# Moving the past-key scores of a decode step to other places in VectorE's and GpSimd's order inside a stick-breaking attention loop

## The diff under test

In VectorE's list the first group of units moves from between the absolute values (L699) and the softplus (L705) to behind the softplus, and that group has two units instead of one. The second group, now of one unit instead of two, no longer waits for GpSimd's mask on the log weights (`s_tm`). In GpSimd's list the fetches that follow the first group move from ahead of the softplus masks to behind them. The number of units, products, reductions and fetches stays as it was.

```diff
             def units_in(n, part):
 
-                lo, hi = (3 * n, 3 * n + 1) if part == 0 else (3 * n + 1, 3 * n + 3)
+                lo, hi = (3 * n, 3 * n + 2) if part == 0 else (3 * n + 2, 3 * n + 3)
                 return [u for u in range(lo, hi) if u < len(units)]
...
@@ VectorE
                         dve.wait_ge(s_zev, 2 * n + h + 1)
                         nc.vector.scalar_tensor_tensor(out=w[:, h, :], in0=z[:, h, :], scalar=-1.0, in1=z[:, h, :],
                                                        op0=ALU.mult, op1=ALU.min).then_inc(s_abs, 1)
-                    for u in units_in(n, 0):
-                        past_scores(u)
                     for h in range(2):
                         dve.wait_ge(s_log, 2 * n + h + 1)
                         nc.vector.scalar_tensor_tensor(out=spl[:, h, :], in0=z[:, h, :], scalar=0.0, in1=w[:, h, :],
...
                         nc.vector.scalar_tensor_tensor(out=sps[:, :], in0=zw, scalar=0.0, in1=ws[:, :], op0=ALU.max,
                                                        op1=ALU.add).then_inc(s_so, 1)
+                    for u in units_in(n, 0):
+                        past_scores(u)
                     for h in range(2):
                         dve.wait_ge(s_c, 2 * n + h + 1)
                         nc.vector.tensor_tensor(w[:, h, :], z[:, h, :], ps[:, 1536 * h:1536 * h + NZ],
...
                         nc.vector.tensor_tensor(ws[:, :], zw, bank(7)[:, 0:256], ALU.subtract).then_inc(s_lw, 1)
-                    dve.wait_ge(s_tm, 2 * n + 2)
                     for u in units_in(n, 1):
                         past_scores(u)
...
@@ GpSimd
                 for n in range(NPAIR):
-                    next_keys(units_in(n, 0))
                     for h in range(2):
                         pool.wait_ge(s_sp, 2 * n + h + 1)
...
                         nc.gpsimd.tensor_tensor(U[:, h, 256:384], S[:, 768:896], U[:, h, 0:128],
                                                 ALU.add).then_inc(s_spm, 1)
+                    next_keys(units_in(n, 0))
                     for h in range(2):
                         pool.wait_ge(s_t, 2 * n + h + 1)
```

## The computation

```python
def sb_attend(q, k, v, q_pos, k_pos, bias):
    z = jnp.einsum('bqhe,bkhe->bhqk', q, k).astype(jnp.float32) * (HEAD_DIM ** -0.5)
    z = z + bias.astype(jnp.float32)[None, :, None, None]
    mask = k_pos[None, :] < q_pos[:, None]
    log_beta = jax.nn.log_sigmoid(z)
    log_rest = jnp.where(mask, jax.nn.log_sigmoid(-z), 0.0)
    tail = lax.cumsum(log_rest, axis=3, reverse=True) - log_rest
    a = jnp.where(mask, jnp.exp(log_beta + tail), 0.0)
    return jnp.einsum('bhqk,bkhe->bqhe', a.astype(v.dtype), v)
...
        # prompt: q, k, v of the 512 new tokens
        o_p = sb_prompt(qkv[:, :, 0], qkv[:, :, 1], qkv[:, :, 2], sb_bias[i])
...
        # decode: the past keys come from the paged cache
        past = cache_kv_a[i][page_table].reshape(db, past_len, 2, N_HEADS_A, HEAD_DIM)
        k_all = jnp.concatenate([past[:, :, 0], qkv_s[:, :, 1]], axis=1)
        v_all = jnp.concatenate([past[:, :, 1], qkv_s[:, :, 2]], axis=1)
        o_s = sb_attend(qkv_s[:, :, 0], k_all, v_all, pos_s, jnp.arange(past_len + t), sb_bias[i])
```

## Baseline

| what | value |
|---|---|
| time, median of 3 runs | 1743.15 us (1742.74 to 1751.7) |
| the profiled execution | 1751.7 us |
| its span | 1749.8 us |
| PE busy | 1470.8 us (84%) |
| DVE busy | 605.3 us (35%) |
| ACT busy | 449.4 us (26%) |
| POOL busy | 470.8 us (27%) |
| 150 to 200 us: PE, DVE, POOL busy | 48.98, 27.04, 20.54 us of 50 |
| 150 to 200 us: granted TensorE clock | 1.00 |

### Profiler output for the unedited kernel

How to read it: one execution, slowest core, us unless ns; L and a number is a source line. 1 busy time by engine, 2 the same in 40 slices (tenths; PEclk the granted TensorE clock), 3 DMA queues, 4 the chain that set the end, 5 groups by cost and what they waited for, 6 DMA issues and landing times. The chain is left out here.

```text
span 1749.8 us, 21728 instructions
## 1 busy us (share of the span) xinstructions
PE 1470.8 (84%) x8250; PEld 1066.5 (61%) x8250; DVE 605.3 (35%) x917; ACT 449.4 (26%) x959; POOL 470.8 (27%) x522
## 2 busy tenths in 40 slices
PE   5999999597699988479998998998876986999882
PEld 4677777344566655267877887877763344666451
DVE  1355443312311111241336336336345724111113
ACT  2334433301122121131332433332420011222110
POOL 3233434200011101116664555555500000111100
PEclk9999999797599999879999999998757966999997
DMA  7744323402799999542221221200306247999994
GB/s 267 277 132 134 121 61 101 166 0 89 277 415 420 420 420 421 195 129 79 68 63 43 68 63 43 69 31 7 135 13 179 71 156 289 415 420 420 421 407 168
DMA packets 148834, 335.72 MB, mean 192 GB/s; under 512 B 51832, under 2 KB 101464, under 8 KB 124064
## 3 DMA queue, kind: packets, MB, share of 16 engines
q1 hardware_dynamic: 133760, 296.73, 45.3%
q0 software_dynamic: 13824, 33.84, 5.3%
q10 hardware_dynamic: 1184, 4.26, 0.6%
HBM read 312.74 MB, written 38.55 MB: 201 GB/s over the span
## 5 line engine op out<-in xcount | busy, mean ns | idle before, releaser
L918 PE MATMUL ps<-wg,oT 128*64 128x256 f32 x1024 | 236.7, 385 | 18.7 <-DMA wd<-in_w_down 17.2
L918 PE MATMUL ps<-wu,oT 128*64 128x256 f32 x1024 | 237.0, 385 | 0.0
L918 PEld LDWEIGHTS ps<-wg,oT 128*64 128x64 f32 x1024 | 139.8, 139 | 71.3 <-DMA wd<-in_w_down 26.2
L1544 PE MATMUL ps<-xqT_b,wB 128*128 128x260 f32 x768 | 180.8, 391 | 0.0
L455 PE MATMUL ps<-xnT_a,wA 128*128 128x260 f32 (+1 forms) x768 | 171.0, 382 | 2.4 <-DMA wA<-in_w_qkv_a 1.4
L918 PEld LDWEIGHTS ps<-wu,oT 128*64 128x64 f32 x1024 | 139.7, 139 | 38.6 <-issue 17.4
L455 PEld LDWEIGHTS ps<-xnT_a,wA 128*128 128x128 f32 x768 | 144.6, 190 | 26.3 <-issue 3.9
L1544 PEld LDWEIGHTS ps<-xqT_b,wB 128*128 128x128 f32 x768 | 145.5, 194 | 22.9 <-issue 1.0
L936 PE MATMUL ps<-wd,hT 128*64 128x512 f32 x512 | 124.0, 601 | 30.4 <-DVE hT L947 30.4
L1309 POOL DMA_INDIRECT y_rows<-ysb,idx x32 | 32.1, 1004 | 434.2 <-DVE ysb L953 434.2
L944 DVE TENSOR_TENSOR h<-sg,ps 64x256 f32<-64x256 f32 x64 | 26.4, 413 | 236.1 <-ACT sg L941 236.1
(11 more groups left out here) (263 smaller groups left out, 2355.1 us busy)
## 6 DMA issues: line engine op xcount, KB each, us to landing
wg<-in_w_gate SPq DMA_DIRECT2D x64, 1024.0 KB, 17.1
wu<-in_w_up SPq DMA_DIRECT2D x64, 1024.0 KB, 19.7
wd<-in_w_down SPq DMA_DIRECT2D x64, 1024.0 KB, 21.3
wA<-in_w_qkv_a SPq DMA_DIRECT2D x24, 512.0 KB, 4.9
wB<-in_w_q_b SPq DMA_DIRECT2D x12, 1024.0 KB, 8.0
wB<-in_w_kv_b SPq DMA_DIRECT2D x24, 256.0 KB, 3.9
o_rows<-ost SPq DMA_DIRECT2D x8, 528.0 KB, 4.9
ost<-o_rows SPq DMA_DIRECT2D x8, 528.0 KB
```

The costliest lines, as they stand in the source:

```text
L918: last = nc.tensor.matmul(bank(q)[lo:lo + CAP, 0:FE], x[:, k, :], wt[:, k, :], start=(k == 0), stop=(k == KT - 1))
L1544: last = nc.tensor.matmul(bank(h)[:, 0:HALF], wB[:, g, kt, 128 * f:128 * f + 128], xT[:, kt, HALF * h:HALF * h + HALF], start=(kt == 0), s ...
```

## Timing with the edit

The edit cost 1.0% of the run time.

The changed kernel took 1766.28 us (median of 4 runs, 1758.04 to 1768.62) against 1747.05 us of the kernel before beside it: a ratio of 1.0103, 95% interval 1.0073 to 1.0133, so slower by 1.0%. Of 21 executions of the changed kernel 20 took 1756.92 to 1771.28 us, and one, left out here, took 4430.95 us. The two profiled spans differ by 1767.8 - 1749.8 = 18.0 us.

A forecast was written before the change was run, and what follows sets the result against it. The prediction took TensorE to bound the loop, waiting on GpSimd's softplus mask. Delays of 5 x 2.0 + 1.0 = 11 us, with about 0.2 us back in pair 0, led to 1754 us, between 1746 and 1762 us.

The forecast's parts named there:

- VectorE has room, so nothing can be gained by moving units: VectorE in the pairs: units cost nothing, as pairs with one or three last 35.3 us; moving them can hardly save anything.
- Each product beside the masks costs GpSimd about 1.0 us: GpSimd's masks of head 0: a unit's product, reading two SBUF operands, was expected to hold GpSimd up about 1.0 us.
- The reductions might block as well, which would double the loss: Units beside GpSimd's masks: if one-operand reductions block too, the loss is about double, 1765 us; no chance of its own.
- 5 x 2.0 + 1.0 = 11 us: TensorE's tails of head 0: start about 2.0 us later in pairs 0 to 4, 1.0 us later in pair 5.
- the 0.2 us that the forecast gave back there: Pair 0: about 0.2 us comes back because a wait for the queries leaves the path.

## Review

### Why the prediction was right in its mechanism and too low in its size

The main cause: the moved products of the decode scores read two operands from SBUF and so hold up GpSimd's softplus masks, for which TensorE waits in every pass of the loop over pairs of heads (a pass is called a pair here). TensorE then waits 2.89 us instead of 1.02 us, and in some pairs it comes back with a lower clock. With those products replaced by reductions of the same length at the same place, the kernel was as fast as before (ratio 0.9995, 0.9977 to 1.0013), where the change itself gave 1.0103 (1.0073 to 1.0133).

The forecast was a loss of 11 us; measured were 1766.28 - 1747.05 = 19.2 us, and 18.0 us between the two traces. The forecast time of 1754 us also stood on an earlier median of the kernel before, 1743.15 us, while beside the changed kernel it took 1747.05 us; so 3.9 us of the miss come from that and from no step of the argument.

Step by step:

- *VectorE has room, so nothing can be gained by moving units.* Right. Before the change pairs 1 to 6, with three units, one or none, all lasted 35.3 us. With the first group of units (a unit is one product and one reduction) put back in place and size, and everything else left changed, the ratio was 1.0002 (0.9984 to 1.0019).
- *Each product beside the masks costs GpSimd about 1.0 us.* Right. A mask of 0.45 us took 1.32 us and an add of 0.45 us took 1.47 us beside the two products: 0.86 + 1.02 = 1.88 us, and pairs without a slow clock lasted 37.17 or 37.18 us instead of 35.3. Masks beside a copy from PSUM, or beside a subtraction with one operand from SBUF and one from PSUM, took as long as masks with nothing beside them (1.87 or 1.88 us for four). The Trainium skill, "SBUF — State Buffer", section "Who interferes with whom", states that a VectorE instruction with two SBUF inputs contends with a GpSimd instruction that reads SBUF; the trace agrees (0.45 to 1.32 us).
- *The reductions might block as well, which would double the loss.* They do not: masks beside a reduction took 0.45 us. The Trainium skill, in the same section of "SBUF — State Buffer", states that `tensor_reduce` never contends on this chip; the trace agrees (0.45 us).
- *GpSimd's lateness passes to TensorE one to one, and that is all: 5 x 2.0 + 1.0 = 11 us.* This is the step that failed: the sum put the work behind the wait at its old length and the lower clock at nothing. The lateness itself was sized well. When the idle stretch of TensorE was filled with extra multiplications, the seven pairs ahead of the last took 257.35 us against 247.28 us before, so 10.1 us (ratio 1.0047, 1.0030 to 1.0065). But in the changed kernel's trace the 18 multiplications behind the longer wait took 5.37, 6.79 and 5.42 us instead of 3.75 us in three pairs, at granted clocks of 0.68, 0.53 and 0.67: 1.62 + 3.04 + 1.67 = 6.3 us on top. The two levels are 2.4 and 1.2 GHz, and a mean of 0.53 says that nearly the whole stretch ran at the lower one. That the idleness brings it is shown from two sides. Filled, the clock was 1.00 from 100 to 300 us and these multiplications took 3.75 us in every pair; and with the units in their old places but GpSimd's chain lengthened by adds, three pairs again took 5.3 to 6.6 us for them and the ratio was 1.0089 (1.0059 to 1.0120).
- The Trainium skill, "TensorE: Matmul & The Clock Gate", section "What's actually happening", says of the clock: "the default state is throttled, and activity releases the throttle." The trace agrees with the sense of it: the clock is 0.53 to 0.68 in three stretches that follow TensorE's idleness.

The trace of the kernel before already held a sign of this, in its last pair. There TensorE waits 15.22 us for GpSimd, and the 36 multiplications behind the wait take 10.17 us at a granted clock of 0.70, where pair 3 needs 3.75 + 3.65 us for its 36:

```profile
...
324.96 10.17 PE L508 MATMUL ps<-work,cst 128*128 128x512 f32 x36 [15.22 <-POOL work L792]
...
```

The account of the 17.8 us that arise in the seven pairs of the changed kernel's trace: 1.73 + 4 x 1.88 + 0.86 = 10.1 us of lateness, 6.3 us of lower clock, and 1.4 us in pair 5. The first pair loses 1.73 us and not 1.88, about the 0.2 us that the forecast gave back there. In pair 5 VectorE began a copy 2.95 us after the multiplication it waits for had ended (288.74 to 291.69 us), and TensorE's weight load waited 1.3 us for it. What delayed that copy is not known; with the gap filled, in the same order of units, pair 5 lasted 36.15 us and showed no such delay, so it is not laid to the change.

### What to carry to other kernels

An engine with idle time is not free to take work anywhere: look at which operations of other engines run beside the new place, which operands both read, and whether the neighbour releases the bounding engine. Here a product beside GpSimd's masks on the log weights stretched them from 1.87 to 2.79 us and cost the kernel nothing, while two products beside its softplus masks cost 1.9 us a pair. When a change lengthens a wait of TensorE, price not only the wait but also the work behind it at the lower clock, as a range, and look at the granted clock of that stretch afterwards.

### What was not expected of the hardware

After waits of about 1.0 us the 18 multiplications always took 3.75 us. In the changed kernel's trace, after waits of 1.87 to 2.90 us, they took 5.4 to 6.8 us in three of five pairs and 3.75 us in the other two. The fall is thus not the same in every pair, and one trace gives only a sample of its cost.

The holding-up goes both ways: the product that started while a mask was running took 1.48 us instead of 1.22 us.
